# Constants in two transfers, and queries, keys and values multiplied in rounded halves

### Which function is being tuned?

```python
mod = (silu(c) @ w_ada + b_ada)
sh_mix, sc_mix, g_mix, sh_ffn, sc_ffn, g_ffn = split(mod, 6)
mod_ctx = silu(c_ctx) @ w_ada[:, :2 * d] + b_ada[:2 * d]
h  = rms_norm(x, g) * (1 + sc_mix) + sh_mix
hc = rms_norm(ctx, g) * (1 + mod_ctx[d:]) + mod_ctx[:d]
p_in = h @ w_in + b_in           # u, v, tq/tk/tv (64 each), nq/nk/nv (512 each), gates
tk_c, tv_c = hc @ w_in[tk, tv];  nk_c, nv_c = hc @ w_in[nk, nv]
tiny = attention(rope(tq), rope(tk) + tk_c, tv + tv_c)         # one head of 64
o_b  = neighbourhood_attention(nq, nk, nv, nk_c, nv_c, rpb)    # 16 heads of 32
o_a  = spatial_gating(u, v, tiny)
x = x + g_mix * ((gate_a * (o_a @ w_up_a) + gate_b * (o_b @ w_up_b)) @ w_out)
...                              # mixture of 64 experts, norm, two more layers
```

### Which lines change?

The constants come in two transfers: the unit matrix and `which` at their old place, the other columns between the weights of the queries and those of the keys. Three matmuls on constants that ran before tiny are taken out. `hT` is copied to float32r by ScalarE (`hup`) and VectorE keeps the remainder (`hl`); the six units of nq, nk and nv are split likewise, the high halves of three of them lying in ring slots 6, 7 and 8, for which the slots after nv are taken in another order. nq, nk and nv are formed in three passes. Some buffers move, and the load of the gating weights (`wsT`) waits for the queries' low half. A few lines that only move (`feature_split`, `first_low`, `first_high`) or pass halves as a pair are left out.

```diff
-for _name, _n in [("ident", P), ("ones", P), ("past01", P), ("future", P), ("own_future", P),
+for _name, _n in [("ident", P), ("which", 2), ("ones", P), ("past01", P), ("future", P), ("own_future", P),
                   ("window", GRID_W), ("zeros", S), ("tcos", TT * 32), ("tsin", TT * 32),
-                  ("pcos", TT * 8), ("psin", TT * 8), ("earlier", P), ("head", P), ("pair", P), ("slot", EXTRA), ("expert", E),
-                  ("which", 2)]:
+                  ("pcos", TT * 8), ("psin", TT * 8), ("earlier", P), ("head", P), ("pair", P), ("slot", EXTRA), ("expert", E)]:
     CONST[_name] = (_at, _n)
     _at += _n
 N_CONST = _at
+
+N_FIRST = CONST["ones"][0]
...
+    units.owner[6] = units.owner[7] = ("win", "nk", 1)
+    units.owner[8] = ("win", "nv", 1)
+    units.slots, units.at = [0, 1, 2, 3, 6, 7, 4, 5, 8], 0
...
+    units.slots = list(range(SLOTS))
     units.at += (SLOTS - 1 - units.at) % SLOTS
...
-FIRST_SPLIT = [("upa", 0, 0), ("upa", 0, 1), ("upb", 0), ("upa", 1, 0), ("upa", 1, 1), ("upb", 1),
+
+FIRST_SPLIT = [("win", name, half) for name in ("nq", "nk", "nv") for half in range(2)]
+FIRST_SPLIT += [("upa", 0, 0), ("upa", 0, 1), ("upb", 0), ("upa", 1, 0), ("upa", 1, 1), ("upb", 1),
                ("wo", 0, 0), ("wo", 0, 1), ("wo", 1, 0), ("wo", 1, 1)]
-FIRST_UPPER = [20480, 24576, 10240, 22528, 12288, 24576, 20480, 10240, 22528, 12288]
+FIRST_UPPER = [18432, 14336, 6, 7, 8, 28416, 20480, 24576, 10240, 22528, 12288, 24576, 20480, 10240, 22528, 12288]
...
-        nq32 = area(10240, 4, S)
+        nq32 = area(22528, 4, S)
+
+        hup = input_split[:, 2048:6144].rearrange("p (w k t) -> p w k t", w=2, k=KT)
+        hl = [input_split[:, at:at + KT * S].rearrange("p (k t) -> p k t", k=KT) for at in (16896, 0)]
...
-        pr, prT = area(12288, 2, CHUNK), area(13312, 2, CHUNK)
+        pr, prT = area(20480, 2, CHUNK), area(21504, 2, CHUNK)
...
                 at = FIRST_UPPER[FIRST_SPLIT.index(key)]
-                return first_upper[:, at - 10240:at - 10240 + SLOT]
+                return ring_low[:, at, :] if at < SLOTS else first_upper[:, at - 10240:at - 10240 + SLOT]
...
-            sp.dma_start(const[:, :], a["consts"]).then_inc(sem("const_landed"), 16)
+            sp.dma_start(const[:, 0:N_FIRST], a["consts"][:, 0:N_FIRST]).then_inc(sem("const_landed"), 16)
             for key in order:
                 if key == ("wo", 1, 1):
 
                     wait_full(sp, ("oaT", 3))
                     load_shared(0)
+                if key == ("win", "nk", 0):
+                    sp.dma_start(const[:, N_FIRST:], a["consts"][:, N_FIRST:]).then_inc(sem("const_rest_landed"), 16)
                 if key[0] not in LAYER_KEYS:
                     load(key)
...
-            pool.dma_start(wsT, a["w_sT"]).then_inc(sem("sgu_landed"), 16)
-
-            pool.wait_ge(sem("const_landed"), 16)
+            pool.wait_ge(sem("const_rest_landed"), 16)
             pool.wait_ge(sem("posb_landed"), 16 * 2 * DR)
             flat = posb.rearrange("p h r c -> p (h r) c")
             nc.gpsimd.tensor_tensor(flat, flat, k("window").unsqueeze(1).to_broadcast([P, NH * DR, GRID_W]),
                                     ALU.add).then_inc(sem("posb_ready"), 1)
+
+            pool.wait_ge(sem("nq_low"), 1)
+            pool.dma_start(wsT, a["w_sT"]).then_inc(sem("sgu_landed"), 16)
...
+            def feature_split(key, right, units_, fts, it):
+                if not isinstance(right, tuple):
+                    right = right[:, 0], right[:, 1]
+                wait_bank(pe, key, it)
+                for s_, f in enumerate(fts):
+                    for n in range(KT):
+                        uk = units_[n // 4]
+                        if s_ == 0 and n % 4 == 0:
+                            wait_split(pe, uk, it)
+                        for i, (a_, b_) in enumerate(PASSES):
+                            last = mm(bank(key)[:, s_ * S:(s_ + 1) * S], halves(uk, CHUNK, it)[a_][:, n % 4, f * P:(f + 1) * P],
+                                      right[b_][:, n, :], start=(n == 0 and i == 0), stop=(n == KT - 1 and i == 2))
                 full(last, key)
...
             mod_columns(1)
-            keep_busy(("tiny", 0), 3)
             for g in range(4):
                 wait_out(pe, ("xT", g))
...
             for p in range(2):
-                feature_major(("nq", p), hT[:, 0], S, both(("win", "nq")), (2 * p, 2 * p + 1))
+                if p == 0:
+                    pe.wait_ge(sem("input_low"), 1)
+                feature_split(("nq", p), (hup[:, 0], hl[0]), both(("win", "nq")), (2 * p, 2 * p + 1), 0)
+
+            def keys_split(f):
+
+                wait_bank(pe, ("nk", f))
+                for n in range(KT):
+                    uk = ("win", "nk", n // 4)
+                    if f == 0 and n % 4 == 0:
+                        wait_split(pe, uk, 0)
+                    high_, low_ = [v[:, n % 4, f * P:(f + 1) * P] for v in halves(uk, CHUNK, 0)]
+                    mm(bank(("nk", f))[:, :], high_, hup[:, :, n, :], start=(n == 0), stop=False)
+                    for j in range(2):
+                        mm(bank(("nk", f))[:, j * S:(j + 1) * S], high_, hl[j][:, n, :], start=False, stop=False)
+                    last = mm(bank(("nk", f))[:, :], low_, hup[:, :, n, :], start=False, stop=(n == KT - 1))
+                full(last, ("nk", f))
+
...
+            pe.wait_ge(sem("const_rest_landed"), 16)
 
             for f, tiny_step in enumerate((tiny_turns, tiny_scores, tiny_probs_turn, tiny_sum)):
-                feature_major(("nk", f), hT.rearrange("p w k t -> p k w t"), 2 * S, both(("win", "nk")), (f,))
+                if f == 0:
+                    pe.wait_ge(sem("input_low"), 2)
+                keys_split(f)
                 tiny_step()
             for t in range(4):
-                token_major(("nv", t), hT[:, t // 2], t % 2, both(("win", "nv")), 4)
+                token_split(("nv", t), (hup[:, t // 2], hl[t // 2]), t % 2, both(("win", "nv")), 4, 0)
...
+            def first_high(*key):
+                wait_weights(act, key)
+                A(upper(key, 0), ring[:, units.place[key][0], :], ACT.Copy).then_inc(sem("first_high_ready"), 1)
+
+            wait_out(act, ("xT", 3))
+            A(hup[:, 0], hT[:, 0], ACT.Copy).then_inc(sem("input_high"), 1)
+            wait_out(act, ("cT", 3))
+            A(hup[:, 1], hT[:, 1], ACT.Copy).then_inc(sem("input_high"), 1)
+            first_high("win", "nq", 0)
+            first_high("win", "nq", 1)
+            for half in range(2):
+                wait_full(act, ("ar", SHIFT_SCALE[3]))
+                first_high("win", "nk", half)
+            wait_full(act, ("tiny", 3))
+            first_high("win", "nv", 0)
+
+            act.wait_ge(sem("tiny_roped"), 1)
+            first_high("win", "nv", 1)
...
-            dve.wait_ge(sem("const_landed"), 16)
+            dve.wait_ge(sem("const_rest_landed"), 16)
...
+            def first_low(*key):
+                dve.wait_ge(sem("first_high_ready"), FIRST_SPLIT.index(key) + 1)
+                V.tensor_tensor(lower(key), ring[:, units.place[key][0], :], upper(key, 0), ALU.subtract)\
+                    .then_inc(sem("first_split_ready"), 1)
+
+            def tiny_out(t):
                 lo = 0 if t < TT else TINY
                 biased_out(("tiny", t), tqkv[:, t, lo:], 3 * TINY, lo)
+
+            dve.wait_ge(sem("input_high"), 1)
+            V.tensor_tensor(hl[0], hT[:, 0], hup[:, 0], ALU.subtract).then_inc(sem("input_low"), 1)
+            first_low("win", "nq", 0)
+            tiny_out(0)
+            first_low("win", "nq", 1)
+            tiny_out(1)
+            tiny_out(2)
+            first_low("win", "nk", 0)
+            tiny_out(3)
+
+            dve.wait_ge(sem("input_high"), 2)
+            V.tensor_tensor(hl[1], hT[:, 1], hup[:, 1], ALU.subtract).then_inc(sem("input_low"), 1)
+            first_low("win", "nk", 1)
...
             V.tensor_tensor(nqs[:, 1], nq32, nqs[:, 0], ALU.subtract).then_inc(sem("nq_low"), 1)
+            first_low("win", "nv", 0)
             keys_low(1)
...
                 V.tensor_scalar(pr[:, t, :], pr[:, t, :], small[:, 14 + t:15 + t], None, ALU.mult).then_inc(sem("tiny_probs"), 1)
+            first_low("win", "nv", 1)
             keys_low(2)
```

More of the change, by code:

```diff
@@ L447, in build @@
             pass
-        with nc.sbuf_tensor("below_first", [P, 10240], F32), nc.sbuf_tensor("first_upper", [P, 16384], F32R) as first_upper:
+        with nc.sbuf_tensor("below_inputs", [P, 8192], F32), nc.sbuf_tensor("input_split", [P, 18944], F32R) as input_split:
+            pass
+        with nc.sbuf_tensor("below_first", [P, 10240], F32), nc.sbuf_tensor("first_upper", [P, 20224], F32R) as first_upper:
             pass
@@ L927, in token_major @@
                 full(last, key)
[L929 to L940, removed]
             def token_split(key, left, t, units_, kts, it, between=None):
+                if not isinstance(left, tuple):
+                    left = left[:, 0], left[:, 1]
```

(13 more changed lines are left out.)

### What does the profiler show before the change?

One profiled execution on the slowest core, in us unless ns is written; L12 is line 12 of the kernel. 1 busy time (PEld: TensorE's weight loads), 2 busy tenths in 40 slices (PEclk: granted clock), 3 DMA queues, 4 the chain that ended last, 5 costly groups with the idle time before them and its releaser, 6 DMA issues.

```text
span 1689.5 us, 21594 instructions
## 1 busy us (share of the span) xinstructions
PE 1630.0 (96%) x9036; PEld 1135.5 (67%) x9037; DVE 824.2 (49%) x1176; ACT 581.9 (34%) x807; POOL 41.4 (2%) x49
## 2 busy tenths in 40 slices
PE   5999999999999999999998999999999999999998
PEld 2744544775444444455546877799997877799997
DVE  3128934663222222222226774874537685766454
ACT  2013431331111111111113666554434475634432
POOL 0310010000000000000000000000000000000000
PEclk9999999999999999999999999999999999999999
DMA  9935873664999999999993443464636443546450
GB/s 358 269 133 198 306 275 126 225 273 165 421 421 421 421 421 421 421 421 421 422 352 125 150 150 133 167 224 164 211 109 215 168 151 130 199 162 213 155 170 26
DMA packets 148288, 418.54 MB, mean 248 GB/s; under 512 B 6960, under 2 KB 55104, under 8 KB 123168
## 3 DMA queue, kind: packets, MB, share of 16 engines
q1 hardware_dynamic: 134688, 335.15, 53.5%
q10 hardware_dynamic: 8784, 63.97, 9.1%
q0 software_dynamic: 4720, 18.03, 3.5%
HBM read 416.07 MB, written 2.95 MB: 248 GB/s over the span
## 4 chain that ended last, share of the span: by engine, by line
PE 91%; DVE 5%; ACT 1%; SPq 1%; issue 1%; DMA 1%; DVEq 0%; ACTq 0%
PE bank L953 18%; PE bank L1272 13%; PE bank L1578 12%; PE bank L1283 7%; PE bank L1528 6%; PE bank L924 6%; PE bank L1254 4%; PE bank L1293 3%; PE bank L893 3%; PE bank L1096 3%; PE bank L1549 3%; PE bank L1374 3%; PE bank L937 2%; SPq L722 1%; PE bank L1439 1%
## 5 line engine op out<-in xcount | busy, mean ns | idle before, releaser
L2415 DVE TENSOR_TENSOR ring_low<-weight_ring,high_ring 128x2048 fp32r<-128x2048 f32 x92 | 207.9, 2288 | 60.7 <-ACT high_ring L1770 60.4
L1272 PE MATMUL bank<-weight_ring,arena 128*64 128x512 f32 x800 | 232.4, 593 | 1.7 <-issue 0.9
L953 PE MATMUL bank<-high_ring,split 128*128 128x512 f32 x608 | 202.1, 407 | 0.0
L953 PE MATMUL bank<-ring_low,split 128*128 128x512 f32 x448 | 181.3, 405 | 0.0
L1272 PEld LDWEIGHTS bank<-weight_ring,arena 128*64 128x64 f32 x800 | 75.4, 137 | 149.2 <-issue 149.1
L1770 ACT ACTIVATE high_ring<-weight_ring 128x2048 fp32r<-128x2048 f32 x92 | 171.6, 1906 | 10.5 <-PE bank L953 5.9
L1578 PE MATMUL bank<-split,ring_low 128*128 128x256 f32 x576 | 162.6, 282 | 0.0
L1578 PE MATMUL bank<-split,high_ring 128*128 128x256 f32 x832 | 148.9, 280 | 0.0
L953 PEld LDWEIGHTS bank<-high_ring,split 128*128 128x128 f32 x608 | 117.9, 194 | 32.6 <-issue 3.5
L1578 PEld LDWEIGHTS bank<-split,high_ring 128*128 128x128 f32 x832 | 128.7, 189 | 0.7
L1283 PE MATMUL bank<-weight_ring,arena 128*64 128x512 f32 x400 | 120.5, 598 | 0.6 <-DVE arena L2335 0.6
(11 more groups left out here) (309 smaller groups left out, 2665.3 us busy)
## 6 DMA issues: line engine op xcount, KB each, us to landing
weight_ring<-in_w_in SPq DMA_DIRECT2D x62, 1024.0 KB, 7.6
weight_ring<-in_w_e_gate SPq DMA_DIRECT2D x49, 1024.0 KB, 8.9
weight_ring<-in_w_e_up SPq DMA_DIRECT2D x49, 1024.0 KB, 12.8
weight_ring<-in_w_e_down ACTq DMA_DIRECT2D x46, 1024.0 KB, 9.8
weight_ring<-in_w_ada SPq DMA_DIRECT2D x24, 1024.0 KB, 13.6
weight_ring<-in_w_ffn_gate SPq DMA_DIRECT2D x22, 1024.0 KB, 5.5
weight_ring<-in_w_ffn_up SPq DMA_DIRECT2D x22, 1024.0 KB, 8.1
weight_ring<-in_w_ffn_down SPq DMA_DIRECT2D x22, 1024.0 KB, 5.7
```

The source lines that it names most:

```text
L953: last = mm(bank(key)[:, :], left[:, a_, n, t * P:(t + 1) * P], wv[b_][:, j, :], start=(n == 0 and i == 0), stop=(n == kts * len(units_) - ...
L1272: last = mm(hidden_bank[side * CAP:(side + 1) * CAP, :].rearrange("p (j n) -> p j n", n=FF), xgT[:, p // 2 % 2, kt, at:at + CAP], hidden_u ...
L2415: V.tensor_tensor(lower(key), ring[:, units.place[key][0], :], upper(key, layer), ALU.subtract)\
```

### What were the times without the change?

| what | us |
|---|---|
| median of the runs | 1688.0 |
| the profiled execution's own time | 1691.31 |
| its span | 1689.5 |
| TensorE busy (share of the span) | 1630.0 (96%) |
| VectorE / ScalarE / GpSimd busy | 824.2 / 581.9 / 41.4 |
| chain that ended last: TensorE's share | 91% |
| high half of a weight unit, 128x2048, ScalarE, mean | 1.906 |
| low half of a weight unit, 128x2048, VectorE, mean | 2.288 |
| last VectorE instruction on the projections (nv) begins | 130.35 |
| last piece of `hT` written (from 40.50, 1.90 long) | 42.40 |
| GpSimd's mask on `posb` begins / takes | 78.63 / 13.66 |

### Faster or slower?

Change in run time: +0.65%.

The changed kernel takes 1698.21 us (median of 5 runs, 1695.87 to 1700.68) against 1687.87 before: a ratio of 1.0065, 95% interval 1.0052 to 1.0079. The forecast was 1679.5.

The account below looks back on a forecast made before the run. TensorE was taken to bound the stretch from tiny to the end of nv: 13 us saved in passes plus 2.1 from moved constants, about 15, less 6 to 7 for waiting and clock, giving 1679.5 us, range 1672 to 1685.

Parts of the forecast that it names:

- The saving in TensorE: Forming nq, nk and nv in three passes of halves: 56 us instead of 69.0, so 13 us less.
- The price of a pass: TensorE matmuls in halves: 0.233 us per pass of 512 columns, about 0.12 at most per pass of 256.
- The start of the stretch: Before tiny: moving some 0.8 MB behind the modulation weights TensorE waits for gives back 2.1 us.
- what the three removed matmuls cover: Before tiny: they cover 5.33 us, hT ready 2.7 us before their end; half-speed clock takes that gain back.
- The failed step: Weight transfers, 52 to 77 us: about 205 GB/s shared with position biases, last nv unit landing at about 77 us.
- 5 us of waiting at the scores of the tiny attention: TensorE there at about 77 us, operands at 82 after ScalarE's split and key eviction: some 5 us of waiting.
- a little: Clock term beside the wait at the tiny scores: a little lost to a lower clock, no separate size given.
- The strongest way to slower: Last nv unit near 95 us, tiny scores at 98, quads 5 us later: 1693 us.
- 4 chances in 100: Whole kernel: chance 0.04 given to slower by over 0.2%.

### Why was the prediction wrong?

**The main cause.** The change made TensorE need the weights of the keys early and split into halves, ScalarE's high and VectorE's low one, while two things that the kernel before had done unnoticed lay in their way: the transfers of the position biases, which slowed the weights, and GpSimd's mask on those biases, which stopped VectorE. TensorE stood for 17.9 us in the middle of the first group of the keys, waiting for the low half of their second weight unit, and the kernel took 1698.2 us. With the mask moved behind the splits the kernel took 1687.3 us instead of 1698.2; with the biases fetched only after the weights of the values, the last ones that this stretch needs, 1675.4; with both 1673.3; the kernel before takes 1687.4. So some 10 us of the loss go when the mask moves, 22 to 23 when the biases move (which moves the mask as well), and with both moved the change gains 14 us.

**The saving in TensorE was right.** 13 us were forecast for queries, keys and values in three passes. In the run with the biases fetched later, the stretch from the end of the tiny projection to the end of the values took 116.47 - 54.60 = 61.9 us against 130.32 - 55.65 = 74.7 before: 12.8 us. The price of a pass was right as well: the queries' 96 passes of 256 columns took 11.36 us, the values' 96 of 512 columns 22.48.

**The start of the stretch was roughly right, and varies.** Moving the constants was to give 2.1 us, and the clock was to eat what the three removed matmuls cover. The last modulation weights landed at 32.8 us in the three profiles of the changed kernel with the mask, the biases or both moved (34.6 before the change), but at 34.3 in the profiled run of the changed kernel itself. There the tiny projection began 2 us earlier than before (42.94 for 44.90), ran at half clock up to about 47.8 (before, up to 45.3) and took 13.0 us instead of 10.8; the queries began at 55.7, as before. In the profile with the biases moved they began at 54.6, in the one with both moved at 52.1, so this term is worth 0 to 3.5 us.

**The failed step: which weights come too late, and for whom.** The forecast summed the bytes of the transfers up to the last unit of the values, found it landing near 77 us, and charged 5 us of waiting at the scores of the tiny attention. That unit landed at 80.4, so the sum was 3 us short. But the second unit of the keys, which TensorE needs before any of the values', was taken to be in time, without a sum of its own. It landed at 74.9, 12.7 us behind the first, because it came while the biases were being fetched; with the biases out of the way the two came 2.7 us apart (about 390 GB/s for 1 MB). TensorE had run out of the first unit at about 72. No wait at the scores showed in any run: with the mask moved, TensorE stood for 8.1 us at the keys and came to the scores only at 90.7.

The trace before showed the slow stretch: there too the second unit of the keys came 13.4 us behind the first, at 69.3 (issued at 34.57, 34.7 us to landing), and TensorE needed it, unsplit, only at about 73. As an estimate, a landing at 69.3 in the changed kernel would have had its two halves, 1.91 and 2.29 us, ready at about 73.5, ahead of the mask at 76.7 and only 1.5 us after TensorE ran out. In the changed kernel it came 5.6 us later, although the same bytes stood ahead of it on SyncE's queue. The moved constants, which now go directly ahead of the keys, are one possible reason; no run put them back, so why it came later is open, and with it how much of the loss a different place for the constants would have saved.

The Trainium skill, in "DMA: Bandwidth & Descriptors" (section Queues, rings and completion order), says that each transfer engine takes turns between the queues that have work for it. The trace agrees in so far as the weights, on SyncE's queue, fell to about 83 GB/s (1 MB in 12.7 us) while GpSimd's queue was at work, with the total near 210 GB/s; no run here shows the size of a turn.

**The term that was missing: VectorE and GpSimd.** The forecast had no term for the low halves that VectorE makes, which is to take them as hidden, nor for the mask beside them. The low half of that late unit took 12.96 us where others of its size took 2.29: it began 0.25 us after GpSimd's 11.06 us mask and ended 2.2 us after it, about its usual length. With the mask moved, the same instruction took 2.29 us, and the kernel 10 to 11 us less. The profile before had the sign: a scaling of 0.49 us that took 5.38 beside the mask and ended 0.3 us after it. In the kernel before with its mask at 94 us, behind the scaling, it took 0.48.

The Trainium skill, in "SBUF — State Buffer" (section Who interferes with whom), says that a VectorE instruction with two SBUF inputs contends with a GpSimd instruction that reads SBUF, that the lock on the ports they share is exclusive, and that the order of issue decides who blocks. The trace agrees: 12.96 us for 2.29, with GpSimd 0.25 us ahead.

**What the stop costs beside its length.** After 17.9 us of standing, TensorE went on at half clock: the second half of the first keys' group took 5.5 us, against 2.8 for half of the next group, which ran at full clock. The forecast had allowed "a little" for this. Before the stop TensorE had also stood for 1.7 us at the start of the keys, for a low half that VectorE did late, behind the keys' first unit. Together, 17.9 + 1.7 + 2.7 = 22.3 us, this is all but 0.6 of what the stretch from the queries to the end of the values took longer than with the biases moved: 84.8 us (55.7 to 140.5) against 61.9.

**The strongest way to slower** was seen in late weights, at the last unit of the values near 95 us. The direction was right, but the unit was another one, and 9.8 of the 17.9 us (17.9 less the 8.1 that were left with the mask moved) came from GpSimd's mask holding VectorE, which the forecast had left out. 4 chances in 100 were too few for a change that puts eight new VectorE instructions of 2.3 us each (six for weights, two for the inputs) into a stretch where GpSimd's mask ran for 13.7 us in the profile before.

### What carries over to other kernels?

When a change makes data needed earlier, work out the landing time of each unit against its own new deadline, not only of the last one, and count the other queues that are busy at that time. Before moving work to VectorE, look for long GpSimd instructions in the same stretch and for VectorE instructions in the old profile that take many times their usual length: here a subtraction of two 128x2048 tensors in SBUF and a scaling of 128x512 in SBUF both waited for the mask's end. Moving one wait on GpSimd, so that the biases were fetched behind the weights, turned 10 us lost into 12 us gained.

### What did the runs show of the hardware that was not expected?

- A VectorE instruction on two SBUF operands made next to no progress beside a GpSimd instruction that began 0.25 us earlier: 12.96 us instead of 2.29, ending 2.2 us after it. A scaling with one 128x512 tensor and a column, all in SBUF, was held too, 5.38 us instead of 0.49. One that read a PSUM bank and one SBUF tensor took its usual 0.75 us beside the mask, and one of 128x1 in SBUF 0.15.
- While GpSimd's position biases were in transfer, a 1 MB weight unit on SyncE's queue took 12.7 us behind the unit before it; without them 2.7 us. The total rate was also lower, about 210 against 388 GB/s, so the biases cost the weights more than their own bytes: at 210 GB/s they moved about 1.6 MB beside the unit, an estimate, which is 4.2 us at 388 GB/s, and the unit came 10 us later.
